# S5 output products with 32-column weights in four column groups, in a hybrid streaming encoder on eight cores

## The chip, the cores and the metric

One Trainium2 chip, eight cores on two dies (cores 0 to 3, 4 to 7). Every core runs the same program on its own data, and no core talks to another. The metric is device time of one execution in microseconds (us): that of the slowest core. Five engines work side by side on a core and meet only at semaphores: TensorE (PE; its weight loads are listed apart as PEld), VectorE (DVE), ScalarE (ACT), GpSimd (POOL), and SyncE (SP), which here only issues DMAs. ACT issues some DMAs too.

## The reference, cut to what matters

One layer: `x += W_out(concat_g[silu(z_g) * mixer_g(u_g)])`, `u = RMSNorm(x) @ W_in`, with four mixers (chunk-band attention, mLSTM, short convolution, S5) and a final RMSNorm. The change lies in the S5 mixer, a complex diagonal state space with 32 groups of 16 channels and 64 complex states each:

```python
bu_re = jnp.einsum('gpc,bsgc->bsgp', bb_re, ug)        # inputs into states (and bu_im)
_, _, x_re, x_im = lax.associative_scan(_ssm_combine, (a_re, a_im, bu_re, bu_im), axis=1)
y = (jnp.einsum('gcp,bsgp->bsgc', C_re, x_re) - jnp.einsum('gcp,bsgp->bsgc', C_im, x_im))
y = y.reshape(Bsz, S, D_GROUP) + D_skip * u32
y = jax.nn.gelu(y)
y = y * jax.nn.sigmoid(y @ w_glu + b_glu)
```

The prompt is 1024 tokens; beside it run 8 streams of 16 tokens. All data are float32.

## The kernel before

**Who computes what.** Core c owns 128 prompt tokens and one stream of 16 tokens (144 tokens, `NO`); what comes before its own tokens it computes again for itself. The columns of `W_in` are cut into tiles of 128. A *heavy* tile runs over past tokens too, as three products of split float32 values (`three_products`, lines 727 to 729); a *light* tile runs over the own tokens alone (`light_half`, line 710: 16 products of 128x144 or 128x146 a tile, in two halves). Results go to three banks of PSUM, `G`, in turn: a tile may start once ACT has emptied the bank of three segments before (`bank_free`). The mixers' small products go to five other banks, `X`.

**The order** is written out by hand on each engine. The stage of the change is `WITH_BAND`: heavy tiles ak and av, i = 0 to 3, with two light tiles behind each (`BESIDE`: cc and cb behind ak, cx and cz behind av). Behind ak i TensorE runs the S5 outputs of feature group i-1 (`s5_outputs`), then lights cc and cb, then `s5_turn(i)`; between the halves of av i it runs `s5_inputs(i)`. So `s5_outputs` 0, 1 and 2 stand in this stage, and `s5_outputs(3)` behind it, between the lights sz 0 and sz 1, followed by `band_scores(0)`, light sz 2, half of sz 3 and `band_turn(0)` of the band attention.

**S5 by blocks.** Eight tokens (`LC`) make a block; the own 144 tokens are 18 blocks (`NOC`). Two groups of channels stand in one of four slices `st`, as a = 0, 1. For one slice and `a`, the 8 x 16 outputs of a block are the states at its start times a table (`Wc`, real and imaginary part) plus its own inputs (`u8s`, 8 tokens x 16 channels on the 128 rows) times a Toeplitz table `Tz`. `XS` holds the states, with a's rows filled and the others zero. In `s5_outputs` the tables are the weights (128x128) and the blocks the moving side: 36 columns (both a) for `Wc`, 18 for `Tz`, lines 935 and 937. That is 16 products a call, and each float32 product is two matmuls with a weight load each in the trace: 32.

**What hangs on it.** ACT waits on `y5_mm`, takes the Gelu from PSUM into `T1` (`s5_gelu`, line 1305), then issues 8 loads of `u8s` for f+2 (line 1298, for f = 0 and 1 alone) and 8 stores of `T1` (line 1310). Behind these in ACT's order stand the two lights' evacuations (`evac_lights`, line 1190) and `s5_turned` (lines 1287, 1288), which copies to `VT` what `s5_inputs(i)` uses as weights (`vt5_ev`). SP's `load_toeplitz` (lines 503, 505) fills `Wc` and `Tz` for the next f, after the first half of cc. After f = 3, `band_scores(0)` needs all four Gelus (`t1_done`) since it writes the same banks; ACT's `band_front(0)` copies, waits for DVE's sum of scores and bias (`s_add`) and takes the exponent that `band_turn(0)` needs in the end. DVE's sum needs `abias`, a DMA that SP issues once the last heavy tile is done.

Of the kernel before, what the change touches and what calls it, by code (L numbers as in the profile page):

```python
# [29 lines left out]
LC = 8  # L30
# [100 lines left out]
def encoder_program(nc, x_own, x_tok, x_0, x_1, x_2, w_all, w_gate, g_in, g_out, gate_cols, m_init, bias_p, bias_s,  # L131
# [19 lines left out]
    with top:  # L151
# [152 lines left out]
        Tz = xt_flat[:, 1152:2176].rearrange("p (h n) -> p h n", h=8)  # L304
        XS = xt_flat[:, 2176:2464].rearrange("p (r s a n) -> p r s a n", r=2, s=4, a=2)
        XE = xt_flat[:, 2464:2480].rearrange("p (r s n) -> p r s n", r=2, s=4)
        XF = xt_flat[:, 2480:2616].rearrange("p (r s n) -> p r s n", r=2, s=4)
        T1 = xt_flat[:, 2616:2760].rearrange("p (h n) -> p h n", h=8)
        s0 = xt_flat[:, 2760:2792].rearrange("p (r n) -> p r n", r=2)
        SX = xt_flat[:, 2792:2808].rearrange("p (a r n) -> p a r n", a=2, r=2)  # L310
        FO = xt_flat[:, 2808:2872].rearrange("p (r s n) -> p r s n", r=2, s=16)
        u8s.append(s5buf("u8b", [128, 8, NC]))
# [156 lines left out]
        def _(sp):  # L469
# [27 lines left out]
            def load_toeplitz(f):  # L497

                sp.wait_ge(kd_out, 16 * 4)
                sp.wait_ge(pairs_out, 64)  # L500
                if f:
                    sp.wait_ge(y5_mm, f)
                sp.dma_start(Wc.rearrange("p r s t c -> p (r s t c)"), kept_w[f]).then_inc(pairs_in, 16)
                for t in range(LC):
                    sp.dma_start(Tz[16 * t:16 * t + 16, :, :],
                                 kd[f].rearrange("h c n -> c h n")[:, :, 16 * t:16 * t + 128]).then_inc(tz_in, 16)
# [4 lines left out]
            for half in HALVES:  # L511
# [84 lines left out]
                if here == ("out", 3, 0):  # L596
                    sp.wait_ge(fo_done, 4)
                    sp.dma_start(s5_out, FO[:, :, :, :]).then_inc(stored, 16)

                    sp.wait_ge(y5_mm, 4)  # L600
                    sp.dma_start(xr[:, :, :], x_own).then_inc(xo_in, 16)
# [97 lines left out]
        def _(pe):  # L699
# [227 lines left out]
            def s5_outputs(f):  # L927
                pe.wait_ge(xs5_done, f + 1)
                pe.wait_ge(tz_in, 16 * LC * (f + 1))
                pe.wait_ge(pairs_in, 16 * f + 16)  # L930
                for st in range(4):

                    both = X[:, 3, 256 + 2 * NOC * st:256 + 2 * NOC * st + 2 * NOC]
                    for ri in range(2):
                        mm(both, Wc[:, ri, st, 1:LC + 1].rearrange("p j c -> p (j c)"), XS[:, ri, st].rearrange("p a n -> p (a n)"), start=(ri == 0), stop=False)
                    for a in range(2):
                        last = mm(both[:, NOC * a:NOC * a + NOC], Tz[:, 2 * st + a], u8s[f % 2][:, 2 * st + a, NC - NOC:NC], start=False, stop=(a == 1))
                last.then_inc(y5_mm, 1)


            def band_scores(i):
                pe.wait_ge(past_scaled, len(HEAVY))
                if i == 0:
                    pe.wait_ge(t1_done, 4)
                    pe.wait_ge(fo_done, 4)
                elif i == 1:
                    pe.wait_ge(sy_done, 1)
                    pe.wait_ge(so_done, 1)
                    pe.wait_ge(sg_done, 4)
                else:  # L950
                    pe.wait_ge(pt_done, i)
                    pe.wait_ge(ay_done, i)
# [116 lines left out]
            for tile in WITH_BAND:  # L1069
                name, i = tile  # L1070
                heavy_half(tile, 0)
                if tile == ("ak", 0):
                    own_turn(1)
                if name == "av":
                    s5_inputs(i)
                heavy_half(tile, 1)
                if name == "ak" and i > 0:
                    s5_outputs(i - 1)
                lights(tile)
                if name == "ak":  # L1080
                    s5_turn(i)
# [3 lines left out]
            s5_outputs(3)  # L1085
            light(("sz", 1))
            band_scores(0)
# [67 lines left out]
        def _(act):  # L1155
# [134 lines left out]
            def load_u8(f):  # L1290

                act.wait_ge(su_out[f], 16)
                if f > 1:
                    act.wait_ge(y5_mm, f - 1)
                else:
                    act.wait_ge(bank_full, PAST_USED)
# [3 lines left out]

            def s5_gelu(f):
                act.wait_ge(y5_mm, f + 1)
                if f:
                    act.wait_ge(gelu_out, 16 * LC * f)
                fn(T1[:, :, :].rearrange("p h n -> p (h n)"), X[:, 3, 256:256 + 8 * NOC], ACT.Gelu_apprx_tanh).then_inc(t1_done, 1)
                if f < 2:
                    load_u8(f + 2)
                act.wait_ge(t1_done, f + 1)
                for t in range(LC):
# [152 lines left out]
            for n, tile in enumerate(WITH_BAND):  # L1462
# [11 lines left out]
                if after:  # L1474
                    high_w(after, 1)
                if name == "ak" and i > 0:
                    s5_gelu(i - 1)
                evac_lights(tile)
                if name == "ak":
                    s5_turned(i)  # L1480

            evac_light(("sz", 0))
            store_heavy(WITH_BAND[-1])
            s5_gelu(3)
            evac_light(("sz", 1))
            band_front(0)
# [577 lines left out]
```

## Time and profile before

| | |
|---|---|
| median of 3 runs | 764.96 us (763.41 to 858.76) |
| the profiled execution | 763.92 us; span of its slowest core 761.8 us |
| spans of its cores | 745.5 to 761.8 us |
| PE busy | 731.5 us, 96% of the span |
| PE weight loads busy | 706.4 us, 93% |
| DVE, ACT, POOL busy | 275.0, 203.2, 169.8 us |
| chain that ended last | PE 75%, DMA 9%, issue 3%, ACT 3%, SP's queue 3%, DVE 3% |

The profile is one execution. A busy TensorE isn't TensorE at its best: a record runs from a matmul's start to its end, and neighbours overlap. So how long a stretch takes is read from starts: that of its first weight load to that of the first one behind it. The page's clock row gives TensorE's granted clock, where 1.00 is 2.4 GHz and 0.50 is 1.2 GHz.

### The profile page before, as it was taken

What the parts mean: (1) busy time and instruction counts of PE and PEld (TensorE: products, weight loads), DVE (VectorE), ACT (ScalarE), POOL (GpSimd) and SP (SyncE); (2) the same over time, 40 slices, a digit from 0 to 9 for tenths busy, and PEclk for the clock granted to TensorE, in tenths of its full rate; (3) what the DMA queues carried; (4) which work ended last, traced back from release to release, by engine and by line L of the source; (5) the groups of instructions that cost most, each with busy time, mean ns of one, the idle gap of its engine ahead of it and who ended that gap; (6) DMA issues with size and microseconds to landing.
All of it is one profiled execution on the core that took longest, in us unless ns stands there. A gap on an engine that the chain in (4) does not pass through costs nothing.

```text
span 761.8 us, 12437 instructions; the slowest of 8 cores (745.5 to 761.8 us)
## 1 busy us (share of the span) xinstructions
PE 731.5 (96%) x5302; PEld 706.4 (93%) x5302; DVE 275.0 (36%) x641; ACT 203.2 (27%) x362; POOL 169.8 (22%) x154
## 2 busy tenths in 40 slices
PE   8999989999899999999999999999999999799895
PEld 7888889999899999999999899999989999698795
DVE  4730582006280997830022107006034051333302
ACT  5785623122111112110102311211212202523222
POOL 1001372131213313312100323332522503000011
PEclk9999999999999999999999999999999999999998
DMA  8999432432405347352199554795595649998451
GB/s 230 308 302 272 137 112 71 152 115 80 153 29 177 87 149 215 109 192 83 22 302 297 177 166 108 215 208 195 127 249 165 151 145 257 315 321 270 137 171 63
DMA packets 54666, 133.97 MB, mean 176 GB/s; under 512 B 13844, under 2 KB 23188, under 8 KB 54068
## 3 DMA queue, kind: packets, MB, share of 16 engines
q1 hardware_dynamic: 37908, 113.58, 50.0%
q10 hardware_dynamic: 16704, 19.61, 8.7%
q8 instruction: 42, 0.69, 0.4%
q14 instruction: 12, 0.10, 0.1%
HBM read 119.24 MB, written 15.95 MB: 177 GB/s over the span
## 4 chain that ended last, share of the span: by engine, by line
PE 75%; DMA 9%; issue 3%; ACT 3%; SPq 3%; DVE 3%; POOL 2%; ACTq 2%; DVEq 0%; POOLq 0%
PE G L710 17%; PE G L727 14%; PE G L728 14%; PE G L729 14%; PE G L1117 6%; DMA xt<-x_tok 5%; DMA abias<-bias_p 2%; DMA wr<-w_all 2%; POOL su_ev L643 1%; SPq L487 1%; PE X L924 1%; POOL wparts L629 1%; ACTq L1298 1%; PE X L970 1%; PE X L840 1%
## 5 line engine op out<-in xcount | busy, mean ns | idle before, releaser
L727 PE MATMUL G<-xhi,wparts 128*128 128x400 f32 (+2 forms) x832 | 269.3, 324 | 7.6 <-POOL wparts L629 4.4
L729 PE MATMUL G<-xhi,wparts 128*128 128x400 f32 (+2 forms) x832 | 265.4, 319 | 0.0
L728 PE MATMUL G<-xlo,wparts 128*128 128x400 f32 (+2 forms) x832 | 265.3, 319 | 0.0
L727 PEld LDWEIGHTS G<-xhi,wparts 128*128 128x128 f32 x832 | 157.3, 189 | 13.9 <-POOL wparts L629 5.1
L728 PEld LDWEIGHTS G<-xlo,wparts 128*128 128x128 f32 x832 | 157.3, 189 | 0.0
L729 PEld LDWEIGHTS G<-xhi,wparts 128*128 128x128 f32 x832 | 157.0, 189 | 0.0
L629 POOL TENSOR_TENSOR wparts<-wr,wparts 128x1024 fp32r<-128x1024 f32 x34 | 83.1, 2445 | 258.0 <-ACT wparts L1177 258.0
L710 PE MATMUL G<-xs,wr 128*128 128x144 f32 (+1 forms) x928 | 124.0, 293 | 3.3 <-DMA wr<-w_all 3.3
L710 PEld LDWEIGHTS G<-xs,wr 128*128 128x128 f32 x928 | 121.0, 195 | 4.1 <-DMA wr<-w_all 3.9
L1177 ACT ACTIVATE wparts<-wr 128x1024 fp32r<-128x1024 f32 x37 | 39.1, 1058 | 136.1 <-PE G L729 136.0
L1845 DVE TENSOR_TENSOR Vt<-X,E 128x768 f32<-128x768 f32 x4 | 3.8, 956 | 136.7 <-PE X L924 136.7
L710 PE MATMUL G<-xs,w_mid 128*128 128x144 f32 x320 | 40.9, 285 | 0.0
L710 PEld LDWEIGHTS G<-xs,w_mid 128*128 128x128 f32 x320 | 39.8, 189 | 0.8 <-issue 0.8
L1550 DVE SCALAR_TENSOR_TENSOR xlo<-xraw,gcol,xhi 128x384 fp32r<-128x384 f32 (+2 forms) x48 | 24.5, 576 | 9.8 <-ACT xhi L1162 9.8
L1162 ACT ACTIVATE xhi<-xraw,gcol 128x384 fp32r<-128x384 f32 (+2 forms) x48 | 24.2, 575 | 8.7 <-DMA xraw<-x 8.6
L1219 ACT ACTIVATE past<-G 128x256 f32<-128x256 f32 (+1 forms) x24 | 10.1, 419 | 61.3 <-PE G L729 61.3
L1190 ACT ACTIVATE u_first<-G 128x144 f32<-128x144 f32 (+1 forms) x20 | 5.9, 293 | 76.1 <-PE G L710 52.1
L694 POOL TENSOR_TENSOR osq<-osq 128x144 f32<-128x144 f32 x5 | 2.5, 490 | 104.7 <-ACT osq L1514 104.7
L643 POOL TENSOR_TENSOR kv_own<-kv_own,Rb 128x144 f32<-128x144 f32 x8 | 3.9, 491 | 92.5 <-ACT past L1219 92.5
L643 POOL TENSOR_TENSOR past<-past,Rb 128x896 f32<-128x896 f32 x8 | 17.5, 2184 | 0.0
L643 POOL TENSOR_TENSOR su_ev<-su_ev,Rb 128x1040 f32<-128x1040 f32 x3 | 13.8, 4602 | 13.2 <-ACT su_ev L1205 9.2
L775 PE MATMUL X<-xhi,gx 128*16 128x384 f32 (+2 forms) x48 | 15.5, 324 | 0.2 <-DVE xlo L1550 0.2
(388 smaller groups left out, 807.1 us busy)
## 6 DMA issues: line engine op xcount, KB each, us to landing
wr<-w_all SPq DMA_DIRECT2D x107, 512.0 KB, 5.9
w_mid<-w_all SPq DMA_DIRECT2D x28, 512.0 KB, 8.6
w_late<-w_all SPq DMA_DIRECT2D x16, 512.0 KB, 8.6
xt<-x_tok SPq DMA_DIRECT2D x9, 512.0 KB, 13.9
xraw<-x SPq DMA_DIRECT2D x4, 800.0 KB, 20.8
xraw<-x SPq DMA_DIRECT2D x8, 384.0 KB, 9.8
xs<-x_tok SPq DMA_DIRECT2D x5, 512.0 KB, 13.4
s_outputs<-xt ACTq DMA_DIRECT2D x4, 576.0 KB, 3.9
```

Of the source, the lines that this page charges most:

```text
L629: g.tensor_tensor(wlo[:, kh], raw((tile, kh)), whi[:, kh].bitcast(F), SUB).then_inc(lo_done, 1)
L643: last = g.tensor_tensor(a, a, roots, MUL)
L710: last = mm(G[:, s % 3, 0:width], raw((tile, kh))[:, k % 8], xs[:, k, NX - width:NX], start=(k == 0), stop=(k == KT - 1))
L727: mm(o, whi[:, kh, k % 8], xhi[r][:, k], start=(k == 0), stop=False)
L728: mm(o, whi[:, kh, k % 8], xlo[r][:, k], start=False, stop=False)
L729: return mm(o, wlo[:, kh, k % 8], xhi[r][:, k], start=False, stop=(k == KT - 1))
L775: last = mm(GX[r], gx[:, k], part[r][:, k], start=(k == 0 and n == 0), stop=(k == KT - 1 and n == 1))
L1117: last = mm(G[:, s % 3, NO * n:NO * n + NO], raw((tile, kh))[:, k % 8], y_tile(OUT_ROWS[k]), start=(k == 8 * halves[0]), stop=(k == 8 * ha ...
L1162: fn(xhi[r][:, k], xraw[r][:, k], ACT.Copy, scale=gcol[:, k:k + 1]).then_inc(x_hi, 1)
L1177: fn(whi[:, kh], raw((tile, kh)), ACT.Copy).then_inc(hi_done, 1)
L1219: fn(past[:, p0:p1], src, ACT.Copy, scale=scale).then_inc(evac_done, 1)
L1550: stt(xlo[r][:, k], xraw[r][:, k], gcol[:, k:k + 1], xhi[r][:, k].bitcast(F), MUL, SUB).then_inc(x_low, 1)
```

## The change

The two sides of each product change places. The weights are now 32 columns wide: for the inputs the last 32 blocks of `u8s` (the last 18 are the own ones), for the states the 32 columns of `xt_flat` that end with `XS`'s 18. The tables move, 128 columns. The result for slice `st` goes to rows 32*st to 32*st+31 of `X[:, 3]`, so the four slices use the four column groups of the array, and blocks stand on rows where table columns stood. A call is 24 products (48 matmuls). ACT copies the 128x256 result to `T0` (`s5_kept`), TensorE turns it with two transposes into `X[:, 4]` (`s5_outputs_turn`), and the Gelu reads it from there. `y5_mm` counts twice a call, `t1_done` too. The turn stands one light tile behind the products (for f = 3 one half), and so does the Gelu on ACT.

```diff
@@ pe @@
-                for st in range(4):
-                    both = X[:, 3, 256 + 2 * NOC * st:256 + 2 * NOC * st + 2 * NOC]
+                for a in range(2):
+                    for st in range(4):
+                        mm(X[32 * st:32 * st + 32, 3, 128 * a:128 * a + 128], u8s[f % 2][:, 2 * st + a, NC - 32:NC], Tz[:, 2 * st + a], start=True, stop=False)
                     for ri in range(2):
-                        mm(both, Wc[:, ri, st, 1:LC + 1].rearrange("p j c -> p (j c)"), XS[:, ri, st].rearrange("p a n -> p (a n)"), start=(ri == 0), stop=False)
-                    for a in range(2):
-                        last = mm(both[:, NOC * a:NOC * a + NOC], Tz[:, 2 * st + a], u8s[f % 2][:, 2 * st + a, NC - NOC:NC], start=False, stop=(a == 1))
+                        for st in range(4):
+                            end = XS_AT + NOC * (8 * ri + 2 * st + a + 1)
+                            last = mm(X[32 * st:32 * st + 32, 3, 128 * a:128 * a + 128], xt_flat[:, end - 32:end],
+                                      Wc[:, ri, st, 1:LC + 1].rearrange("p j c -> p (j c)"), start=False, stop=(ri == 1))
+                last.then_inc(y5_mm, 1)
+
+            def s5_outputs_turn(f):
+                pe.wait_ge(t1_done, 2 * f + 1)
+                for a in range(2):
+                    last = tr(X[:, 4, 128 * a:128 * a + 128], T0[:, 128 * a:128 * a + 128], ident[:, :])
                 last.then_inc(y5_mm, 1)
@@ pe, in the order of WITH_BAND @@
-                lights(tile)
+                first, second = BESIDE[tile]
+                light(first)
+                if name == "ak" and i > 0:
+                    s5_outputs_turn(i - 1)
+                light(second)
@@ pe, behind it @@
             s5_outputs(3)
-            light(("sz", 1))
+            light(("sz", 1), lambda: s5_outputs_turn(3))
             band_scores(0)
@@ act @@
-            def s5_gelu(f):
-                act.wait_ge(y5_mm, f + 1)
+            def s5_kept(f):
+                act.wait_ge(y5_mm, 2 * f + 1)
                 if f:
                     act.wait_ge(gelu_out, 16 * LC * f)
-                fn(T1[:, :, :].rearrange("p h n -> p (h n)"), X[:, 3, 256:256 + 8 * NOC], ACT.Gelu_apprx_tanh).then_inc(t1_done, 1)
+                fn(T0, X[:, 3, 0:256], ACT.Copy).then_inc(t1_done, 1)
+
+            def s5_gelu(f):
+                act.wait_ge(y5_mm, 2 * f + 2)
+                fn(T1.rearrange("p (s a) n -> p a s n", a=2), X[:, 4, 0:256].rearrange("p (a s n) -> p a s n", a=2, s=4)[:, :, :, 32 - NOC:32], ACT.Gelu_apprx_tanh).then_inc(t1_done, 1)
@@ act, in the order of WITH_BAND @@
                 if name == "ak" and i > 0:
+                    s5_kept(i - 1)
+                evac_light(BESIDE[tile][0])
+                if name == "ak" and i > 0:
                     s5_gelu(i - 1)
-                evac_lights(tile)
+                evac_light(BESIDE[tile][1])
@@ act, behind it @@
+            s5_kept(3)
+            evac_light(("sz", 1))
             s5_gelu(3)
-            evac_light(("sz", 1))
             band_front(0)
```

The other edits move the small buffers in `xt_flat` to make room for `T0` (`T1` lies in it) and let the waits of SP and ACT count `y5_mm` and `t1_done` in twos.

**TensorE, behind ak 1.** Rows give the line, the result and its inputs, and the shape; xN is a count of products. `G` rows are the lights cc and cb, `X<-ident,Vt` is `s5_turn(1)`. Before:

```order
L729 MATMUL G<-xhi,wparts 128x400
L935 MATMUL X<-xt,Wc 128x36 x2
L937 MATMUL X<-u8a,xt 128x18 x2
L935 MATMUL X<-xt,Wc 128x36 x2
L937 MATMUL X<-u8a,xt 128x18 x2
L935 MATMUL X<-xt,Wc 128x36 x2
L937 MATMUL X<-u8a,xt 128x18 x2
L935 MATMUL X<-xt,Wc 128x36 x2
L937 MATMUL X<-u8a,xt 128x18 x2
L710 MATMUL G<-xs,wr 128x146 x16
L710 MATMUL G<-xs,w_mid 128x144 x16
L914 MATMUL X<-ident,Vt 128x128 x8
```

With the change:

```order
L731 MATMUL G<-xhi,wparts 128x400
L937 MATMUL X<-xt,u8a 32x128 x4
L941 MATMUL X<-Wc,xt 32x128 x8
L937 MATMUL X<-xt,u8a 32x128 x4
L941 MATMUL X<-Wc,xt 32x128 x8
L712 MATMUL G<-xs,wr 128x146 x16
L948 MATMUL X<-ident,xt 128x128 x2
L712 MATMUL G<-xs,w_mid 128x144 x16
L916 MATMUL X<-ident,Vt 128x128 x8
```

The 16 products of a call became 24 of another shape at the same place, and two transposes stand between the lights.

**ACT, at the same place.** Rows in brackets show the semaphores waited for. Before, the Gelu (L1305), 16 DMA issues (L1298, L1310), both evacuations (L1190) and the copies to `VT`:

```order
L1305 ACT_TABLE_LOAD
L1305 ACTIVATE xt<-X 128x144 [waits y5_mm]
L1298 DMA u8a<-su_scratch 16x8x130 [waits y5_mm,su_out2]
L1298 DMA u8a<-su_scratch 16x8x130 x7
L1310 DMA s_gelu<-xt 16x8x18 [waits t1_done]
L1310 DMA s_gelu<-xt 16x8x18 x7
L1190 ACTIVATE u_first<-G 128x146 [waits light_done]
L1190 ACTIVATE xt<-G 128x144 [waits light_done]
L1287 ACTIVATE VT<-X 128x512 [waits vt5_mm]
L1288 ACTIVATE VT<-X 128x512
```

With the change:

```order
L1320 ACTIVATE xt<-X 128x256 [waits y5_mm]
L1205 ACTIVATE u_first<-G 128x146 [waits light_done]
L1324 ACT_TABLE_LOAD
L1324 ACTIVATE xt<-X 128x2x4x18 [waits y5_mm]
L1313 DMA u8a<-su_scratch 16x8x130 [waits y5_mm,su_out2]
L1313 DMA u8a<-su_scratch 16x8x130 x7
L1329 DMA s_gelu<-xt 16x8x18 [waits t1_done]
L1329 DMA s_gelu<-xt 16x8x18 x7
L1205 ACTIVATE xt<-G 128x144 [waits light_done]
L1302 ACTIVATE VT<-X 128x512 [waits vt5_mm]
L1303 ACTIVATE VT<-X 128x512
```

The first light's evacuation moved ahead of the Gelu and its DMA issues; the Gelu, its issues, the second evacuation and the copies to `VT` moved behind the first light.

**ACT, behind f = 3.** Here `u_last<-G` is the evacuation of sz 1 and `avn<-X` the start of `band_front(0)`. Before:

```order
L1305 ACT_TABLE_LOAD [waits gelu_out]
L1305 ACTIVATE xt<-X 128x144 [waits y5_mm]
L1310 DMA s_gelu<-xt 16x8x18 [waits t1_done]
L1310 DMA s_gelu<-xt 16x8x18 x7
L1190 ACT_TABLE_LOAD
L1190 ACTIVATE u_last<-G 128x144 [waits light_done]
L1317 ACTIVATE avn<-X 128x512 [waits av_mm]
L1320 ACTIVATE avn<-X 128x128 [waits s_add]
```

With the change:

```order
L1320 ACTIVATE xt<-X 128x256 [waits gelu_out,y5_mm]
L1205 ACTIVATE u_last<-G 128x144 [waits light_done]
L1324 ACT_TABLE_LOAD
L1324 ACTIVATE xt<-X 128x2x4x18 [waits y5_mm]
L1329 DMA s_gelu<-xt 16x8x18 [waits t1_done]
L1329 DMA s_gelu<-xt 16x8x18 x7
L1336 ACTIVATE avn<-X 128x512 [waits av_mm]
L1339 ACTIVATE avn<-X 128x128 [waits s_add]
```

The Gelu's table load moved behind the evacuation of sz 1, and the load of the table for sz 1 is gone.

## Rows read from the trace of the kernel before

**Rows 1.** The page's busy line, and spans and clock by core.

```profile
PE 731.5 (96%) x5302; PEld 706.4 (93%) x5302; DVE 275.0 (36%) x641; ACT 203.2 (27%) x362; POOL 169.8 (22%) x154
...
core 1: 761.8 us, clock 0.985
...
core 4: 760.1 us, clock 0.985
```

**Rows 2.** Timeline, core 1, weight loads: start us, us, operation, count.

```profile
488.58 0.59 PEld L935 LDWEIGHTS X<-xt,Wc 128*128 128x128 f32 x4
...
492.22 5.71 PEld L710 LDWEIGHTS G<-xs,wr 128*128 128x128 f32 x32
...
501.79 0.92 PEld L914 LDWEIGHTS X<-ident,Vt 128*128 128x128 f32 x8
510.11 1.75 PEld L924 LDWEIGHTS X<-u8b,VT 128*64 128x64 f32 x32 [0.27 <-issue]
...
541.48 0.59 PEld L935 LDWEIGHTS X<-xt,Wc 128*128 128x128 f32 x4
...
594.54 0.59 PEld L935 LDWEIGHTS X<-xt,Wc 128*128 128x128 f32 x4
...
637.01 0.53 PEld L935 LDWEIGHTS X<-xt,Wc 128*128 128x128 f32 x4
```

**Rows 3.** The same on core 2.

```profile
481.76 0.59 PEld L935 LDWEIGHTS X<-xt,Wc 128*128 128x128 f32 x4
485.40 4.04 PEld L710 LDWEIGHTS G<-xs,wr 128*128 128x128 f32 x32
...
584.17 0.59 PEld L935 LDWEIGHTS X<-xt,Wc 128*128 128x128 f32 x4
```

**Rows 4.** Core 1 by stretch, line 710 alone: stretch, PE busy, PEld busy, clock, DMA, GB/s.

```profile
494.00:495.00 1.00, 1.00 (x6) 1.00 (x6) 0.50 0.47 91
```

**Rows 5.** Core 1, who waited for whom: us in total, times, longest.

```profile
PE G L727 <- ACT u_first L1190: 1.6, 1, 1.6
```

**Rows 6.** Timeline, core 4, weight loads: the four calls' starts.

```profile
490.44 0.59 PEld L935 LDWEIGHTS X<-xt,Wc 128*128 128x128 f32 x4
...
542.75 0.59 PEld L935 LDWEIGHTS X<-xt,Wc 128*128 128x128 f32 x4
...
595.61 0.59 PEld L935 LDWEIGHTS X<-xt,Wc 128*128 128x128 f32 x4
...
636.40 0.54 PEld L935 LDWEIGHTS X<-xt,Wc 128*128 128x128 f32 x4
```

**Rows 7.** Timeline, core 1, weight loads of other products with 32-column weights.

```profile
262.26 0.40 PEld L901 LDWEIGHTS X<-xt,CS 128*32 128x32 f32 x16
262.86 0.19 PEld L727 LDWEIGHTS G<-xhi,wparts 128*128 128x128 f32 x1 [0.20 <-issue]
...
671.59 0.81 PEld L1006 LDWEIGHTS X<-vc,sPT 128*32 128x32 f32 x32
```

**Rows 8.** Core 1, ranges for line 901: duration ns min/median/max, first and last start.

```profile
L901 PEld LDWEIGHTS X<-xt,CS x64: 106/109/112, 262.3 to 348.9; 128*32 128x32 f32 x64
```

**Rows 9.** Timeline, core 1, ACT behind the call of f = 0.

```profile
490.43 1.28 ACT L1305 ACT_TABLE_LOAD   x1
...
492.50 3.68 ACTq L1298 DMA_DIRECT2D u8a<-su_scratch  x8
496.23 7.82 ACTq L1310 DMA_DIRECT2D s_gelu<-xt  x8
504.09 0.29 ACT L1190 ACTIVATE u_first<-G 128x146 f32<-128x146 f32 x1 [11.36 <-issue]
...
504.93 0.62 ACT L1288 ACTIVATE VT<-X 128x512 f32<-128x512 f32 x1
```

**Rows 10.** Timeline, core 1, SP's queue: the Toeplitz loads after f = 0 and f = 2.

```profile
496.70 7.55 SPq L505 DMA_DIRECT2D xt<-s_kernels  x8
...
602.79 5.46 SPq L505 DMA_DIRECT2D xt<-s_kernels  x8
```

**Rows 11.** Timeline, core 4, ACT behind f = 3.

```profile
640.51 5.36 ACTq L1310 DMA_DIRECT2D s_gelu<-xt  x8
...
649.48 0.28 ACT L1320 ACTIVATE avn<-X 128x128 f32<-128x128 f32 x1 [1.49 <-DVE aS L1896]
```

More of the change, by code:

```diff
@@ L304, in encoder_program @@
         Tz = xt_flat[:, 1152:2176].rearrange("p (h n) -> p h n", h=8)
-        XS = xt_flat[:, 2176:2464].rearrange("p (r s a n) -> p r s a n", r=2, s=4, a=2)
+        XS_AT = 2176
+        XS = xt_flat[:, XS_AT:XS_AT + 288].rearrange("p (r s a n) -> p r s a n", r=2, s=4, a=2)
         XE = xt_flat[:, 2464:2480].rearrange("p (r s n) -> p r s n", r=2, s=4)
         XF = xt_flat[:, 2480:2616].rearrange("p (r s n) -> p r s n", r=2, s=4)
[L308 to L311, printed above, removed]
+        s0 = xt_flat[:, 2616:2648].rearrange("p (r n) -> p r n", r=2)
+        SX = xt_flat[:, 2648:2664].rearrange("p (a r n) -> p a r n", a=2, r=2)
+        FO = xt_flat[:, 2664:2728].rearrange("p (r s n) -> p r s n", r=2, s=16)
+        T0 = xt_flat[:, 2728:2984]
+        T1 = xt_flat[:, 2728:2872].rearrange("p (h n) -> p h n", h=8)
         u8s.append(s5buf("u8b", [128, 8, NC]))
@@ L501, in load_toeplitz @@
                 if f:
-                    sp.wait_ge(y5_mm, f)
+                    sp.wait_ge(y5_mm, 2 * f - 1)
                 sp.dma_start(Wc.rearrange("p r s t c -> p (r s t c)"), kept_w[f]).then_inc(pairs_in, 16)
@@ L598, in _ @@
                     sp.dma_start(s5_out, FO[:, :, :, :]).then_inc(stored, 16)
-                    sp.wait_ge(y5_mm, 4)
+                    sp.wait_ge(y5_mm, 7)
                     sp.dma_start(xr[:, :, :], x_own).then_inc(xo_in, 16)
@@ L943, in band_scores @@
                 if i == 0:
-                    pe.wait_ge(t1_done, 4)
+                    pe.wait_ge(t1_done, 8)
                     pe.wait_ge(fo_done, 4)
@@ L1293, in load_u8 @@
                 if f > 1:
-                    act.wait_ge(y5_mm, f - 1)
+                    act.wait_ge(y5_mm, 2 * f - 3)
                 else:
@@ L1299, in load_u8 @@
                                   uT[f].rearrange("(h c) i n -> i c h n", h=8)[LC - 1 - t]).then_inc(u8_in[f % 2], 16)
-            def s5_gelu(f):
-                act.wait_ge(y5_mm, f + 1)
+            def s5_kept(f):
+                act.wait_ge(y5_mm, 2 * f + 1)
                 if f:
                     act.wait_ge(gelu_out, 16 * LC * f)
-                fn(T1[:, :, :].rearrange("p h n -> p (h n)"), X[:, 3, 256:256 + 8 * NOC], ACT.Gelu_apprx_tanh).then_inc(t1_done, 1)
+                fn(T0, X[:, 3, 0:256], ACT.Copy).then_inc(t1_done, 1)
+            def s5_gelu(f):
+                act.wait_ge(y5_mm, 2 * f + 2)
+                fn(T1.rearrange("p (s a) n -> p a s n", a=2), X[:, 4, 0:256].rearrange("p (a s n) -> p a s n", a=2, s=4)[:, :, :, 32 - NOC:32], ACT.Gelu_apprx_tanh).then_inc(t1_done, 1)
                 if f < 2:
                     load_u8(f + 2)
-                act.wait_ge(t1_done, f + 1)
+                act.wait_ge(t1_done, 2 * f + 2)
                 for t in range(LC):
```

## The prediction

> **What bounds the kernel now.** First the page and the spans: TensorE is busy 96% of the slowest core's span, and cores 1 and 4 end at 761.8 and 760.1 us [rows 1]. So a microsecond taken from TensorE counts, as long as no wait stands behind it. Then the timeline of weight loads around the calls of `s5_outputs`. Call 0 starts at 488.58 and the light behind it at 492.22: 3.64 us for 32 loads, 114 ns each, though the moving side has but 18 or 36 columns [rows 2]. The light that follows takes 5.65 us on core 1 (5.71 as recorded) and 4.04 on core 2 for the same 32 matmuls [rows 2, 3]: its weight loads start 6 a microsecond, and the granted clock of that stretch is 0.50, so 1.2 GHz, with a TensorE that was never idle ahead of it but ran the thin products of `s5_outputs` [rows 4]. A call thus costs 3.64 us, and at times 1.65 more behind it.
>
> How often? From call 0 to call 2 core 2 takes 102.41 us, 51.2 for each heavy pair [rows 3]. Core 1 takes 52.90 and 53.06: 1.7 too much in the first (the slow light) and 1.86 in the second [rows 2]. The second isn't clock: TensorE waited 1.6 us once, at the next heavy tile, for ACT's evacuation of cc, which stands behind ACT's 16 DMA issues [rows 5]. From call 2 to call 3 core 4 takes 40.79 us and core 1 42.47, 1.68 more [rows 2, 6]; I take that for a second slow light. Core 4 takes 52.31 and 52.86: 1.1 and 1.66 too much [rows 6]. Above the clean pace core 1 loses 5.2 us and core 4 2.8.
>
> **TensorE's part of the change.** A call becomes 24 products, 48 matmuls with 32-column weights spread over four column groups. The trace has the like: 16 such loads of `s5_kernels` in 0.40 us and 32 in the stream's values in 0.81, both 25 ns apart, with 128 columns moving, and a gap of 0.20 us ahead of the next wide load [rows 7]. 48 x 25 ns = 1.2 us; with 0.20 on the way out, and as much on the way in (an estimate by the same row), 1.6 us. The two transposes are of the kind of `s5_turn`, 8 in 0.92 us [rows 2]: 0.23. So 3.64 - 1.6 - 0.23 = **1.8 us less a call**. The bounds of one matmul are 25 ns and the 114 ns of today's.
>
> One record speaks against it: a 32-column load lasts 106 to 112 ns by itself, four times its distance to the next [rows 8]. It goes because neighbours overlap. The Trainium skill (TensorE: Matmul & The Clock Gate, Part 3, What overlaps and what doesn't) says that a weight load overlaps matmuls in flight only when its row groups differ. By that rule this kernel's loads, which all fill the 128 rows, would not overlap, and a call would cost what the third rival below gives; the 25 ns of both places here go against it, and the measurement decides.
>
> The clock: behind `s5_kernels`, products of the new kind, the next matmuls start at their usual pace. I take it that after the new call, under half as long and with 128 moving columns in four groups, the light keeps 2.4 GHz. This gives back the 1.65 us wherever it was lost.
>
> **ACT's part.** One copy of 128x256 more, which has the whole light cc to hide in, is free. If it weren't, the turn would be late by its half microsecond. The evacuation of cc now stands ahead of the DMA issues. So the wait of [rows 5] goes, and it can't come back, as the copy and that evacuation have nothing slow ahead.
>
> What moves behind is later: Gelu, issues, the evacuation of cb and the copies to `VT`, for which `s5_inputs` waits. From the start of a call: call 1.6, cc 4.0, turn 0.25, cb 4.0, so `s5_turn` starts at 9.8, and `s5_inputs` 8.3 later (501.79 to 510.11 [rows 2]), at 18.1 us. ACT: cc done at 5.8, its evacuation 0.3, the table load 1.28 [rows 9] (it can no longer run ahead, as cc's evacuation is waited for), the Gelu 0.3: 7.7. Then the DMA issues. Today they take 3.68 and 7.82 us, the slower 8 beside SP's Toeplitz loads, which start at 496.70 and take 7.55; alone ACT needs 0.46 each and SP 0.68 (5.46 for 8) [rows 9, 10]. SP's start keeps its place (half of cc plus about 0.9 us, 4.7), so SP has 3 us alone and is done at 11.6; ACT gets some 4 issued by then and the other 12 at 0.46: done at 17.0. Then cb's evacuation and the two copies, 504.09 to 505.55 less one evacuation, 1.3 us [rows 9]: 18.3. It is 0.2 us late, in calls 0 and 1. At today's 11.5 us of issuing it would be 20.5, and 2.4 us late. After call 2 there are only 8 issues, and nothing is late.
>
> **Behind f = 3.** The gain of call 3 isn't passed on: `abias` is issued when the last heavy tile ends, ahead of the call, and in the end DVE's sum with it lets ACT go on, at 649.48 on core 4 [rows 11]. The call starts at 636.40 there [rows 6]; with 1.6, sz 1 and the turn 4.2, the evacuation's 0.5, table load 1.28 and Gelu 0.3 the Gelu ends at 644.3. `band_scores(0)` now waits some 2 us for it and ends up half a microsecond later than today, still ahead of `abias`. The 8 issues (5.36 [rows 11]) end at 649.7 and the copy of 0.6 behind them at 650.3: **0.8 us late** on core 4. The table load that sz 1 no longer needs is in that count. The stores leave some 4 us later too, and SP waits for them before it loads `gl`; weights queued behind are delayed as much in issue, but the DMA rings are full then, so I count nothing; if TensorE runs into them it costs up to those 4 us.
>
> **The sum.** Calls 0, 1, 2: 3 x 1.8 = 5.4. Core 1: 5.4 + 5.2 - 0.4 (two late `VT`) = 10.2, nothing at f = 3: 751.6. Core 4: 5.4 + 2.8 - 0.4 - 0.8 = 7.0: 753.1. Core 4 becomes the slowest, and the span falls from 761.8 by 8.7. The profiled execution took 763.9 (span and 2 around it), so 755.2; the median of the runs shown, 765.0, stands 1.1 above it. I forecast **756 us**, 1.2% less. Within 2% (about what a measurement of this kernel can tell from no change) means 750 to 780.
>
> **The rivals.**
> - *The clock's share stays* (2 in 10): falls come at other places or behind the turn or the shorter call. For it speaks that core 1's place of loss differs from core 4's, so falls depend on more than the call. Then the calls and ACT's wait alone count: core 1 gains 5.4 + 1.9 - 0.4 = 6.9 and core 4 5.4 + 1.1 - 0.4 - 0.8 = 5.3. Both end at 754.8 to 754.9, 6.9 less than today: 758, and with one fall more 760: **758 to 760 us**.
> - *ACT's queue becomes the wait* (1.2 in 10): place `s5_inputs(1)` and `(2)`, waiting for `VT` behind 16 issues. It's late by D - 9.1 us, D being the time of the issues. At today's D, 11.5, twice 2.4 instead of 0.2: **760 to 761 us**. It turns the whole into a loss when 2 x (D - 9.1) passes the 9 us of gain, at D over 13.6 us. If all 16 issues were as slow as the 8 beside SP's (7.82 / 8 = 0.98 each), D would be 15.7 and the time 756 + 2 x 6.6 - 0.4: **about 769 us**. This loss holds 0.5 of the 1.2, and is the rival on the other side. Against it: SP starts 3 us ahead.
> - *The column groups don't overlap* (0.3 in 10): 48 loads of 109 ns one after another, 5.2 us; with 0.4 and 0.23 a call is 2.2 us longer, three calls 6.6, less the 1.9 of ACT's wait on core 1: **769 us**. It turns at 62 ns a matmul. The 25 ns speak against it.
> - *More comes out* (0.8 in 10): no late `VT`, `abias` lands earlier and f = 3 gives its 1.8 too, and falls of the clock elsewhere go as well: **750 to 752 us**.
>
> The forecast's own case holds 5.7 in 10, at 752 to 758 us.
>
> **How the numbers follow.** The range, 750 to 762, takes in the forecast, the clock rival, most of the queue rival and most of the better one; what is left out is the loss, the missing overlap and a little of both ends, 1.5 in 10. Faster by over 2% needs under 750: a part of the better case, 0.04. Slower by over 2% needs 15 us, which no case gives: 0.01. Within 2%: 0.95.
>
> **What would show it.** Right: a call's loads within 1.2 to 1.3 us, the next wide load 1.6 us after the heavy tile's end; clock 1.00 in the light behind each call on all cores; 51.2 - 1.8 = 49.4 us from call to call; no wait on `u_first` from ACT; ACT's issues done within 9.1 us; ACT's copy ahead of the exponent at f = 3 within a microsecond of `s_add`. Wrong: loads over 60 ns apart; 0.50 in the lights; TensorE waiting at line 926 of the changed kernel (`s5_inputs`) for the copies to `VT` by more than a microsecond; a wait for weights in the output stage, where SP sat on the stores of the Gelus.

## The result, and the profile after

The changed kernel takes 756.46 us (median of 4 runs, 755.19 to 757.34) against 765.18 for the kernel before on the same chip (median of 4, one of them 858.76). The ratio is 0.9892, with a 95% interval of [0.9868, 0.9917]: 1.1% less, within 2%, and 0.5 us from the forecast. The profiled execution took 756.48, its slowest core 754.3. In some runs one die shows a lower clock, whatever the kernel; the ratios, and the medians given with the experiments, leave those out.

The page's busy line, to be held against [rows 1], and the lines of the chain that ended last:

```profile
PE 721.5 (96%) x5374; PEld 694.2 (92%) x5374; DVE 274.8 (36%) x641; ACT 203.4 (27%) x365; POOL 170.2 (23%) x154
...
PE 75%; DMA 11%; issue 3%; SPq 3%; POOL 2%; ACT 2%; DVE 2%; ACTq 1%; DVEq 0%; POOLq 0%
PE G L712 19%; PE G L729 15%; PE G L731 14%; PE G L730 14%; PE G L1132 5%; DMA xt<-x_tok 5%; DMA s_gelu<-xt 2%; SPq L489 2%; POOL su_ev L645 1%; DMA abias<-bias_p 1%; DMA wr<-w_all 1%; DMA w_mid<-w_all 1%; PE X L926 1%; POOL wparts L631 1%; ACTq L1329 1%
```

TensorE has 72 instructions more (5302 + 4 x 18) and 10 us less to do. New in the chain is `s_gelu<-xt`, the stores of the Gelus.

The timeline of weight loads on core 6 (start, duration, line, operation, count, idle time before), with the four calls of `s5_outputs`. It answers to [rows 2, 3, 6]:

```profile
486.76 0.16 PEld L937 LDWEIGHTS X<-xt,u8a 128*32 128x32 f32 x8 [0.27 <-issue]
486.90 0.46 PEld L941 LDWEIGHTS X<-Wc,xt 128*32 128x32 f32 x16
487.33 0.24 PEld L937 LDWEIGHTS X<-xt,u8a 128*32 128x32 f32 x8
487.55 0.46 PEld L941 LDWEIGHTS X<-Wc,xt 128*32 128x32 f32 x16
488.21 4.04 PEld L712 LDWEIGHTS G<-xs,wr 128*128 128x128 f32 x32 [0.20 <-issue]
492.18 0.26 PEld L948 LDWEIGHTS X<-ident,xt 128*128 128x128 f32 x2
...
536.26 0.16 PEld L937 LDWEIGHTS X<-xt,u8b 128*32 128x32 f32 x8 [0.27 <-issue]
...
585.76 0.16 PEld L937 LDWEIGHTS X<-xt,u8a 128*32 128x32 f32 x8 [0.27 <-issue]
...
624.78 0.16 PEld L937 LDWEIGHTS X<-xt,u8b 128*32 128x32 f32 x8
...
635.04 5.18 PEld L712 LDWEIGHTS G<-xs,wr 128*128 128x128 f32 x32 [0.22 <-issue]
```

48 loads stand in 1.25 us, and from the first of them to the wide load behind is 1.45. With 0.27 ahead and 0.24 for the transposes that is 1.96 us instead of 3.64. The light behind the call takes 4.04 us, at full clock, by stretch for line 712 alone (stretch, PE busy, PEld busy, clock, DMA, GB/s), where [rows 4] had 0.50:

```profile
488.20:492.20 4.00, 3.99 (x32) 3.99 (x32) 1.00 0.17 18
...
635.00:637.00 2.00, 1.96 (x8) 1.96 (x9) 0.50 0.94 279
```

The second row belongs to the light at 635.04. The clock does fall there, far behind the call and after a wait of TensorE that is new, and once more from 661 to 668 us, in and behind the wait for weights that the next lines show. Who waited for whom on core 6, behind the fourth call (us in total, times, longest):

```profile
PE X L981 <- DVE aS L1925: 4.4, 4, 2.7
...
PE G L1132 <- DMA w_mid<-w_all: 3.3, 1, 3.3
```

and on TensorE alone, core 5 (the first row of the two was there on all 8 cores, with the same 2.0):

```profile
PE X L966 <- issue: 2.0, 1, 2.0
...
PE G L1132 <- DMA w_mid<-w_all: 0.4, 1, 0.4
```

The time of a core can be cut in three: up to call 0, from call 0 to call 3, and the tail from call 3 to the end.

| | to call 0 | call 0 to call 3 | tail | span |
|---|---|---|---|---|
| before, core 1 (slowest) | 488.6 | 148.4 | 124.8 | 761.8 |
| after, core 6 (slowest) | 486.8 | 138.0 | 129.5 | 754.3 |
| before, mean of 8 cores | 485.2 | 146.2 | 123.0 | 754.4 |
| after, mean of 8 cores | 484.4 | 138.1 | 127.0 | 749.4 |

So the calls gave 10.4 us on the slowest core (8.2 in the mean), and 4.7 (4.0 in the mean) were given back behind the fourth. The experiments ask why the first part came out, and what the second is made of.

### The profile page after: what moved, and what is told of

The parts are those of the page before. It is cut to its first block, busy times and chain, and to the rows that moved or that the text cites. A ratio compares the mean times of both kernels' runs of the same rounds, so it can differ in the third digit from the quotient of the medians.

```text
span 754.3 us, 12584 instructions; the slowest of 8 cores (744.3 to 754.3 us)
## 1 busy us (share of the span) xinstructions
PE 721.5 (96%) x5374; PEld 694.2 (92%) x5374; DVE 274.8 (36%) x641; ACT 203.4 (27%) x365; POOL 170.2 (23%) x154
## 4 chain that ended last, share of the span: by engine, by line
PE 75%; DMA 11%; issue 3%; SPq 3%; POOL 2%; ACT 2%; DVE 2%; ACTq 1%; DVEq 0%; POOLq 0%
PE G L712 19%; PE G L729 15%; PE G L731 14%; PE G L730 14%; PE G L1132 5%; DMA xt<-x_tok 5%; DMA s_gelu<-xt 2%; SPq L489 2%; POOL su_ev L645 1%; DMA abias<-bias_p 1%; DMA wr<-w_all 1%; DMA w_mid<-w_all 1%; PE X L926 1%; POOL wparts L631 1%; ACTq L1329 1%
## 5 line engine op out<-in xcount | busy, mean ns | idle before, releaser
L712 PE MATMUL G<-xs,wr 128*128 128x144 f32 (+1 forms) x928 | 121.0, 288 | 2.1 <-DMA wr<-w_all 2.1
L712 PEld LDWEIGHTS G<-xs,wr 128*128 128x128 f32 x928 | 117.9, 191 | 3.8 <-DMA wr<-w_all 2.7
```

Source lines behind the costliest of these rows:

```text
L712: last = mm(G[:, s % 3, 0:width], raw((tile, kh))[:, k % 8], xs[:, k, NX - width:NX], start=(k == 0), stop=(k == KT - 1))
```

## Experiments: what makes the call short

**One column group.** All four slices are written to rows 0 to 31, each product by itself, so the same 48 matmuls have the same weights and moving data, but share one group. The S5 outputs of the kernel are not computed by this one.

```diff
-mm(X[32 * st:32 * st + 32, 3, 128 * a:128 * a + 128], u8s[f % 2][:, 2 * st + a, NC - 32:NC], Tz[:, 2 * st + a], start=True, stop=False)
+mm(X[0:32, 3, 128 * a:128 * a + 128], u8s[f % 2][:, 2 * st + a, NC - 32:NC], Tz[:, 2 * st + a], start=True, stop=True)
```

(the products with `Wc` in the same way.)

> The changed kernel with all four slices' results on rows 0 to 31, so all products in one column group, each a group of its own without accumulation; the S5 outputs are not computed. If the 25 ns a matmul come from column groups working side by side, the 48 matmuls now stand about 107 ns apart, a call takes 5.5 us, and the time rises by 3 x 4 = 12 us. If narrow weights alone are what makes them quick, they stay at 25 ns and nothing changes.

Timeline of weight loads, core 1 of this kernel:

```profile
480.44 0.79 PEld L937 LDWEIGHTS X<-xt,u8a 128*32 128x32 f32 x8 [0.27 <-issue]
481.23 1.75 PEld L941 LDWEIGHTS X<-Wc,xt 128*32 128x32 f32 x16
...
485.79 4.04 PEld L712 LDWEIGHTS G<-xs,wr 128*128 128x128 f32 x32 [0.20 <-issue]
```

16 products with `Wc` take 1.75 us instead of 0.46. From call to call it takes 53.37 us instead of 49.50, so a call is 3.87 us longer. From the first load to the wide one are 5.35 us (480.44 to 485.79), 0.20 of them the gap: 107 ns a matmul. That is the length of a load as the records have it [rows 8], now one behind the other. The one run took 771.21 us. So narrow weights by themselves don't give the 25 to 27 ns; they come with the four groups. The edit also has all products write the same rows of PSUM one after another. That the loads and not these writes space them is argued from the 107 ns, not shown apart. The light behind this call of 5.36 us keeps its pace, on all cores and behind each of the first three calls. The rule of the Trainium skill weighed in the prediction (TensorE: Matmul & The Clock Gate, Part 3, What overlaps and what doesn't) would have made a call equally long in both kernels, since every load fills the 128 rows in both; by these rows it does not hold for column groups.

**The thin products twice.** The kernel before, with the four slices of `s5_outputs` run a second time.

```diff
-for st in range(4):
+for st in 2 * (0, 1, 2, 3):
```

> The kernel before with each call of the S5 output products made twice in a row, with the same result. A call's thin products then last 7.3 us. If the thin products are what lowers the clock, the light behind every call of f = 0 to 2 runs at 0.50 for a time on every core, and calls stand more than 51.2 + 3.64 = 54.8 us apart by 1.7 us or more. If the falls hang on something else (place in the stage, what stands around), they are as rare as before: 5 to 7 of 24 lights.

Timeline of weight loads, core 1, call 0 (six rows of 0.53 and five of 0.97 are left out):

```profile
489.30 0.59 PEld L935 LDWEIGHTS X<-xt,Wc 128*128 128x128 f32 x4
...
492.50 0.53 PEld L937 LDWEIGHTS X<-u8a,xt 128*128 128x128 f32 x4
492.94 0.93 PEld L935 LDWEIGHTS X<-xt,Wc 128*128 128x128 f32 x4
493.75 0.97 PEld L937 LDWEIGHTS X<-u8a,xt 128*128 128x128 f32 x4
...
498.87 0.97 PEld L937 LDWEIGHTS X<-u8a,xt 128*128 128x128 f32 x4
499.73 5.75 PEld L710 LDWEIGHTS G<-xs,wr 128*128 128x128 f32 x32
```

By stretch, the granted clock of the products' second half and of the light behind them (line 710 alone is counted as busy):

```profile
496.90:499.90 3.00, 0.11 (x1) 0.17 (x1) 0.50 0.00 0
499.90:502.70 2.80, 2.80 (x12) 2.80 (x13) 0.50 0.40 48
```

TensorE is never idle here, and the clock goes to 1.2 GHz in the midst of the thin products. From call 0 to call 1 it takes 59.7 us on every core, where 51.2 + 3.64 = 54.8 would do without it: 4.9 lost (3.2 or more from call 1 to call 2). The one run took 804.51 us, but that is not the price of the edit: on cores 2 and 3 the granted clock is also 0.81 from 197 to 355 us, ahead of any call, and on cores 4 and 5 for most of 564 to 723 us. Cores 0 and 1 have none of it and end at 772.5 and 781.0 us.

**The new products three times.** The changed kernel, with a call as long as the old one.

```diff
-for a in range(2):
+for a in 3 * (0, 1):
```

> The changed kernel with the column-group products of each call made three times in a row, with the same result: the call then lasts about 4.1 us (3 x 1.2 and the gaps), longer than the 3.64 of the kernel before. If thin products lower the clock, it stays at 1.00 behind every call, calls stand 49.5 + 2.5 = 52.0 us apart on all cores, and the time is about 764. If it is the length of the stretch, the falls are back: 1.7 us more behind a third of the calls.

Core 1, timeline of weight loads, the end of call 0 and the light behind it:

```profile
482.04 0.46 PEld L941 LDWEIGHTS X<-Wc,xt 128*32 128x32 f32 x16
482.69 4.04 PEld L712 LDWEIGHTS G<-xs,wr 128*128 128x128 f32 x32 [0.20 <-issue]
```

and its clock by stretch:

```profile
483.00:487.00 4.00, 3.95 (x32) 3.83 (x31) 1.00 0.21 60
```

From call to call it is 52.12 us in 12 of 16 cases (2.62 more for 96 matmuls, 27 ns each); the longest, 53.42 on core 7, has a wait of 1.2 us at `s5_inputs` for ACT's copies. The call lasts about 4.1 us and is thus longer than the old one, and the light behind it takes 4.04 all the same. So it is not the length of the call that kept the clock in the changed kernel, but the kind of work in it. It isn't the four groups either, since the clock stays with one group too (above). Whether it is the 128 moving columns or the narrow weights, no run separates. The run took 766.76 us, where 764 was expected; on its slowest core, 2, the granted clock was 0.81 from 727 to 758 us.

**ACT's order alone.** The kernel before, with the evacuation of cc ahead of the Gelu and its DMA issues.

```diff
 if name == "ak" and i > 0:
+    evac_light(BESIDE[tile][0])
     s5_gelu(i - 1)
-evac_lights(tile)
+evac_light(BESIDE[tile][1])
```

(on all heavy tiles, as in the changed kernel.)

> The kernel before with only ACT's order of the change in the heavy stage: the evacuation of cc ahead of the Gelu and its DMA issues. Prediction's step: TensorE's wait of 1.6 us for that evacuation, behind call 1, goes, and nothing else changes: 1 to 1.9 us less than before, 763 to 764. Rival: the copies to VT come late instead and TensorE waits for them, up to 2.4 us in calls 0 and 1: the same as before or up to 3 us slower.

760.12 us, ratio to the kernel before 0.9999 [0.9981, 1.0017]: not the 1 to 1.9 us less that was expected. TensorE no longer waits for `u_first`, which in the kernel before cost 0.8 to 2.3 us once on cores 1, 3, 4 and 7. But on four cores, the same four, it now waits once at `s5_inputs` for the copies to `VT`, which still stand behind the DMA issues: 1.4, 0.6, 0.4 and 1.2 us. Core 1, who waited for whom, and ACT's issues ahead of that wait:

```profile
PE X L924 <- ACT VT L1288: 1.4, 1, 1.4
...
545.81 8.04 ACTq L1310 DMA_DIRECT2D s_gelu<-xt  x8
```

The mean over the cores is 0.8 us for the old wait and 0.45 for the new one. The other distances over 51.2 us are those of the clock (about 52.9 on five cores behind call 0, less often behind the others). So the reordering in part moves the wait to another place, the rival written down ahead of this run, and by itself it is worth nothing that 12 runs can tell.

**The turn at once.** The transposes directly behind the products, for f = 0 to 2, so that they wait for ACT's copy.

```diff
 s5_outputs(i - 1)
+s5_outputs_turn(i - 1)
 first, second = BESIDE[tile]
 light(first)
-if name == "ak" and i > 0:
-    s5_outputs_turn(i - 1)
```

> The changed kernel with the two transposes of f = 0 to 2 straight behind the products instead of behind light cc. TensorE then waits for ACT's copy, by my working 0.2 us of latency and 0.45 of copy plus the way back: 0.8 to 1.0 us a call, 3 us in all, near 759.5. Rival: TensorE already runs behind by its own pipeline and waits 0.3 us a call at most, under 1 us in all.

Core 1, timeline of weight loads:

```profile
486.23 0.20 PEld L948 LDWEIGHTS X<-ident,xt 128*128 128x128 f32 x2 [0.77 <-ACT xt L1319]
```

TensorE waits 0.77 us, and a call costs 0.54 more (50.04 from call to call, on all cores). The cover that the light cc gives to the copy is worth that half microsecond, as the prediction had it. It is less than the 0.8 to 1.0 us that was expected of this run. The profiled run took 755.93.

## Experiments: what the tail is made of

First ACT on core 6 of the changed kernel, timeline, behind f = 0 and behind f = 3:

```profile
492.79 0.33 ACTq L1313 DMA_DIRECT2D u8a<-su_scratch  x1
492.81 1.28 ACT L1324 ACT_TABLE_LOAD   x1
...
494.11 0.29 ACT L1324 ACTIVATE xt<-X 128x144 f32<-128x144 f32 x1
494.58 2.42 ACTq L1313 DMA_DIRECT2D u8a<-su_scratch  x4
497.05 5.95 ACTq L1329 DMA_DIRECT2D s_gelu<-xt  x8
...
632.28 0.29 ACT L1324 ACTIVATE xt<-X 128x144 f32<-128x144 f32 x1
632.60 7.32 ACTq L1329 DMA_DIRECT2D s_gelu<-xt  x8
639.97 0.60 ACT L1336 ACTIVATE avn<-X 128x512 f32<-128x512 f32 x1 [7.40 <-issue]
...
640.47 0.27 ACT L1339 ACTIVATE avn<-X 128x128 f32<-128x128 f32 x1
```

DVE's sum with `abias` on the same core:

```profile
636.47 0.41 DVE L1919 SCALAR_TENSOR_TENSOR aS<-X,abias 128x256 f32<-128x256 f32 x1
```

The sum ends at 636.88, and ACT's copy behind it starts at 640.47: 3.6 us late, because ACT is still issuing stores. These 8 take 5.5 to 7.7 us on the eight cores (mean 6.6); before they took 4.0 to 5.7 (mean 4.7). Over the cores the copy is 1.1 to 4.4 us late, 2.7 in the mean, and it starts 14.9 us behind the fourth call, where it was 12.9. The sum itself was held up by `band_scores` on 6 of the 8 cores and by `abias` on two; before, `abias` came last on five.

The chain that ended last on core 6, behind the fourth call (start, us, what):

```profile
639.20 15.02 DMA s_gelu<-xt
654.23 0.38 SPq L597
654.65 8.10 DMA w_mid<-w_all
662.89 4.18 PE G L1132 x16
```

SP sits on the stores until they have landed, loads `gl`, and only then issues the weights for which TensorE then waits 3.3 us.

The edits below take these waits one by one. All on one table, each a mean over the 8 cores of one profile, in us: the tail; TensorE's wait for the late Gelu (line 966); its waits for the softmax (line 981, 970 before); its waits for weights; and what the clock adds to the lights sz 1, sz 2 and the second half of sz 3, which stands behind the softmax wait.

| kernel | tail | Gelu | softmax | weights | clock |
|---|---|---|---|---|---|
| before | 123.0 | 0 | 3.1 | 1.0 | 0.8 |
| before, ACT's order alone | 125.3 | 0 | 2.8 | 2.6 | 0.7 |
| changed | 127.0 | 2.0 | 4.4 | 1.9 | 1.0 |
| changed, again | 125.1 | 2.0 | 3.6 | 1.9 | 0.7 |
| changed, Gelu first | 125.7 | 0 | 3.9 | 3.4 | 0.6 |
| changed, SP's wait later | 124.2 | 2.0 | 4.4 | 0.4 | 1.0 |
| both | 124.8 | 0 | 4.5 | 2.1 | 0.6 |
| both, again | 123.9 | 0 | 4.3 | 1.7 | 0.7 |
| both, SP's wait later still | 127.3 | 0 | 4.0 | 3.0 | 0.5 |
| changed, old form at f = 3 | 124.7 | 0 | 2.3 | 2.9 | 0.8 |

**ACT: the Gelu ahead of sz 1's evacuation** (f = 3).

```diff
 s5_kept(3)
+s5_gelu(3)
 evac_light(("sz", 1))
-s5_gelu(3)
```

> The changed kernel with one swap on ACT behind f = 3: the Gelu of call 3 (and its 8 stores) stands ahead of the evacuation of light sz 1. My theory: behind f = 3 the change lost time twice, since the Gelu ends 2 us after sz 1 (TensorE waits 2.0 us ahead of the band's scores), its stores are issued 4 us later, and SP, which waits for them to land, loads the weights behind them late (TensorE waits 3.3 us on the slowest core). With the swap the Gelu ends in the middle of sz 1, the 2.0 us wait is gone, SP gets on about 3.5 us earlier, the wait for w_mid falls under 1 us: about 3 us less, near 753.5. Rival: abias lands when it lands and sets the band's first step anyway, and the DMA rings deliver w_mid no earlier: within 1 us of the changed kernel, near 756.

751.68 us, 0.9885 [0.9865, 0.9905] to the kernel before. By the ratio 0.9892 the changed kernel itself would take 752.3 here, so the edit gives under a microsecond, not the 3 us expected, and the intervals overlap. The wait of 2.0 is gone on all cores, and with it the fall of the clock in the light behind it (timeline of weight loads, core 0; its light took 5.12 in the changed kernel):

```profile
625.85 0.59 PEld L966 LDWEIGHTS X<-ident,av 128*128 128x128 f32 x5
627.88 3.97 PEld L712 LDWEIGHTS G<-xs,wr 128*128 128x128 f32 x32
```

In the changed kernel the light behind the 2.0 us wait takes 4.0 to 5.2 us, 4.63 in the mean; here, and in the two kernels below that share this edit (four executions of 8 cores in all), it takes 3.97 on every core. So the late Gelu costs a wait of 2.0 and 0.66 of clock in that light. What the edit gives back in the tail is less, for two reasons. The clock now falls one place later, behind the softmax wait, on four cores; there the second half of sz 3 loses 0.6 us in the mean, where it was 0.3 (core 1):

```profile
641.83 3.58 PEld L712 LDWEIGHTS G<-xs,w_late 128*128 128x128 f32 x16
```

At full clock it is 2.02. And TensorE now runs into the weights on every core, 2.1 to 4.7 us. Who waited for whom, core 0:

```profile
PE G L1132 <- DMA w_mid<-w_all: 4.2, 1, 4.2
```

**SP: the wait on the stores one place later**, behind the weights of output tile 3 and no longer of tile 2.

```diff
-if here == ("out", 2, 0):
+if here == ("out", 3, 0):
```

> The changed kernel with SP's wait for the Gelu's stores (and the load of gl behind it) moved by one tile, from behind the weights of output tile 2 to behind those of tile 3. My theory: those weights (w_mid) are issued some 4 us earlier and TensorE's wait for them, 3.3 us on the slowest core, goes; ACT's delay ahead of the band's first exponent stays. 2 to 3 us less, near 754. Rival (my prediction's assumption): the rings are full, the weights land no earlier, the wait stays and nothing changes, 756.5.

752.52 us, 0.9893 [0.9868, 0.9919], the ratio of the changed kernel, where 2 to 3 us less were expected. The wait for `w_mid` is gone on 7 of 8 cores, which points to SP's wait; but it isn't all that delays the weights, since with the Gelu early as well ("both" in the table) TensorE waits for them again. The softmax is no earlier, and TensorE waits at line 981 instead; core 0:

```profile
PE X L981 <- DVE aS L1925: 6.8, 4, 4.8
PE X L966 <- issue: 2.0, 1, 2.0
```

The wait on the Gelu stays. By its ratio this edit is no better than the first, nor than none.

**Both**, the two edits above in one kernel.

> Both swaps together. If the Gelu's lateness is the cause of both waits, this adds nothing to the swap on ACT alone: near 753.5. If SP's blocking has a share of its own, the two add up: near 752. If neither is the bound, 756.

0.9874 [0.985, 0.9898] (its runs 750.24, 750.29 and 751.11). Once more, on another chip:

> The two swaps once more (Gelu of call 3 ahead of the evacuation of sz 1, SP's wait behind the weights of output tile 3), beside the changed kernel on one chip: 1.5 to 3 us less than it, if the tail's loss lies in the late Gelu and SP's wait; the same, if it is the DMA rings.

751.57 us, 0.9883 [0.9858, 0.9907]. This has the lowest ratio of the versions, but its interval overlaps with that of the changed kernel; that it is better is not shown.

**Both, and SP's wait another place later.**

```diff
-if here == ("out", 2, 0):
+if here == ("out", 4, 0):
```

> As both swaps, with SP's wait one tile later still, behind the weights of output tile 4. If SP's blocking still costs something, this gives up to 1 us more than both swaps; if the rings are full by then, the same time.

754.24 us, 0.9929 [0.9903, 0.9956]: 0.5 points worse than both, not better. The profile is of its longest run, 760.02 us, where the next one took 754.43, so its waits may be larger than usual. Who waited for whom, core 5 (such a wait for `gl` on 5 of 8 cores, 0.6 to 3.1 us):

```profile
PE X L981 <- DVE aS L1925: 5.9, 4, 4.1
PE G L1132 <- DMA w_mid<-w_all: 2.6, 1, 2.6
PE X L1033 <- DMA gl<-s_gelu: 2.0, 1, 2.0
```

`gl` itself is now late at line 1033. The wait for weights is longer too, 3.0 us in the mean; why, and whether in other runs also, is open.

**The old form at f = 3 alone**, the new one at the first three.

```diff
-s5_outputs(3)
-light(("sz", 1), lambda: s5_outputs_turn(3))
+s5_outputs_thin(3)
+light(("sz", 1))
```

> The change at calls 0, 1 and 2 alone; call 3 and its Gelu as in the kernel before (thin products, Gelu at once, ahead of the evacuation of sz 1). My theory: call 3 in its new form gains nothing, since what follows waits for DMAs, and loses what its late Gelu, stores and SP's wait cost: so this is 1 to 3 us faster than the changed kernel, with no 2.0 us wait ahead of the band's scores and a stretch from call 3 to the end as before, 123 to 125 us. Rival: the stretch is longer only by chance of the DMAs' landing, and this is as fast as the changed kernel or, with 1.8 us more of TensorE's work, slower.

(`s5_outputs_thin` is the products of the kernel before; ACT as before, too.) 751.88 us, 0.9889 [0.9858, 0.9921]: as good as the whole change, where 1 to 3 us less were expected. From call 2 to the end it takes 163.75 us in the mean of the cores; less the 39.0 between the calls, the tail is 124.7. With the old call the clock falls in the light behind it on 4 of 8 cores, to 5.5 us from 4.0.

**The changed kernel again**, beside these.

> The changed kernel once more, on the chip and in the rounds of the three below, to have all of them against one time of before. A time of 0.989 of before again, and a stretch from call 3 to the end (span less call 3's start) of some 126.5 us on the mean of the cores; before showed 123.0 in its profile and 125.3 in the kernel with ACT's order alone, which has the same code there.

Two runs, 753.71 and 752.61 us, against a median of 759.91 for the kernel before: 0.990 to 0.992, as at first. Its tail bounds what can be said of tails: the same code has 127.0 and 125.1 in two executions. The kernel before and its sibling with ACT's order, which have the same code in the tail, have 123.0 and 125.3. (The kernel with the turn at once, with the changed kernel's code there, has 125.7.) By the means of both pairs the change costs the tail 126.0 - 124.1 = 1.9 us. Two executions of the same code differ by as much, and the chips differ, so the size of this loss is not shown; the wait of 2.0 us inside it is. The table's columns say from what: 2.0 for the Gelu and 1.0 for the softmax come in, the weights and the clock are about alike in both pairs, and the call's own 1.7 go out, 1.3 together; the rest is not assigned. The slowest core's 4.7 hold this and the scatter.

## Why the prediction was right, and where it was not

- **The call.** Right: 1.6 us foreseen from the heavy tile's end to the light and 0.27 + 1.45 = 1.72 measured, the turn 0.23 and 0.24. From call to call it takes 49.50 us instead of the 49.4 foreseen. With one group it is 107 ns a matmul, so the overlap comes with the groups; the rival without overlap would have needed that here (its sum, 6.6 less 1.9 on top of 765.0, gives 769.7 and not 769).
- **The clock.** Right: behind the first three calls there is no fall in 24 lights, where both profiles of the old products have some. The prediction argued from three things, the shorter call, the 128 moving columns and the four groups. Tripling the new products takes out the first and the one column group the last; that it is the moving columns, and not the narrow weights, is left unshown. The rival of the staying clock had one true part, a fall at another place: behind the 2.0 us wait, 0.4 to 0.7 us in the mean, gone from there with that wait, but in part back behind the next one.
- **ACT's wait of 1.6 us.** Gone as foreseen, but the kernel before with ACT's order alone is no faster, and waits for the copies to `VT` on the same four cores instead. As a term of core 1's sum it was right, as a gain of the median it is not seen.
- **ACT's queue.** In time, by two errors that cancel. The issues took D = 10.2 us on core 6, not 9.3, but began 6.0 us behind the call and not 7.7: the first loads of `u8a` start at 492.79, beside the table load and ahead of the Gelu, where the working had them behind both. The price of an issue was wrong too: 0.46 us "alone" and 0.98 beside SP's Toeplitz loads. On core 6 those loads took 4.19 us and were done at 495.54 (line 507 of the changed kernel), yet the stores that began at 497.05 took 5.95, 0.74 each. The issues were done 16.2 us behind the call (17.0 foreseen), and the copies to `VT` were late on one core, by 0.3 us, instead of twice 0.2. In later profiles it was up to 1.6 on one or two cores, so the rival was near.
- **The step that failed** is the part behind f = 3. "`band_scores(0)` now waits some 2 us for it" is exact, but "ends up half a microsecond later than today, still ahead of `abias`" held on two cores of eight. ACT's copy, "**0.8 us late** on core 4", was 1.1 late there, but 2.7 in the mean and 4.4 on core 5: the 8 issues were put at the 5.36 us of [rows 11] and took 6.6. The sum put 0.8 on core 4 and nothing on the others; some 1.9 us, as rough as that figure is, would have been nearer for the mean of the cores. And the wait of 2.0 us, which the prediction took to be covered by the wait for `abias`, was not: on 6 of 8 cores `band_scores` itself came last.
- **SP's wait on the stores**, "I count nothing; if TensorE runs into them it costs up to those 4 us". On the slowest core it did run into them, for 3.3 us, and moving SP's wait alone takes most such waits away. Yet in the mean they are 1.9 us in both profiles of the changed kernel against 1.0 and 2.6 of the old tail: that the change makes them longer is not shown. Nothing in the mean was thus fair, nothing for the slowest core was not, since its weights can be late by that much in either kernel.

On the slowest core, the calls gave 10.4 us, the part ahead of them 1.8 (the change has nothing there; cores and executions differ), and the tail took 4.7: 7.5 us, where 8.7 was foreseen. The number came out close because the gain between the calls was sized well and what failed is small against it. There is luck in it too. Cores 1 and 4, for which the sum was made (751.6 and 753.1), ended at 750.5 and 751.4, but they also reached call 0 3.2 and 5.8 us earlier than in the profile before, which no term foresaw; and the slowest core is now core 6, at 754.3 where it had been at 751.5. In the mean of the cores the gain is 5.0 us, from 754.4 to 749.4.

What stays open: which part of the tail's loss beyond the 2.0 us wait is the change and which is where the DMA transfers happen to land, as one profile of 8 cores does not tell 1 us from the other; why the third place for SP's wait is slower; and which property of the new products keeps the clock.

## What to carry to other kernels

Where few columns move against full weights, make the few columns the weights and spread them over the four column groups: here a product went from 114 to 27 ns a matmul, and the work behind it kept its clock, which was worth another 1.7 us wherever it had been lost. Ask where such a gain can be passed on. At the fourth call it met ACT's Gelu, stores and copy, each in the way of the next, and leaving the old form there was as fast. Where a step moves into a crowded stretch, take its DMA issues at the slowest of their kind in the trace, not at those of the quiet place that it leaves.

## What the runs showed of the hardware

A TensorE that is busy without a gap can fall to 1.2 GHz when what it runs is thin: 32 more matmuls of 18 or 36 moving columns brought it down in the midst of the products, 0.53 us for four loads becoming 0.97, and all eight cores lost the same 4.9 us at the first call. 32-column weights of 128 rows go 27 ns a matmul in four column groups and 107 in one. ACT's DMA issues began together with its table load (492.79 and 492.81 us on core 6) and ran on beside it, ahead of the Gelu that stands before them in the program. And the 8 stores of the last Gelu took ACT between 3.97 and 7.65 us to issue in the two profiles of before and after. What sets this is not shown: SP's issues beside them don't, as behind call 0 SP was issuing for over 0.9 of the time on all cores before (4.2 to 7.8 us) and for 0.1 to 0.35 of it after (5.1 to 6.8 us).
